# Reordering the query, key-norm and decay work of a hybrid decoder step

## The chip, the cores and the metric

The kernel runs on the 8 cores of one Trainium2 chip, each with its own share of the work. The metric is the device time of one execution, in microseconds (us): that of the slowest core. A core has a matrix engine (PE, TensorE), a vector engine (DVE, VectorE), an activation engine (ACT, ScalarE), a general one (POOL, GpSimd) and a queue engine (SP, SyncE) that issues most transfers. Engines run their own instruction streams in order and meet at semaphores only.

## The reference, cut to what matters

One step of a decoder layer with two branches, attention (A) and gated DeltaNet (B), for a prompt of 1024 tokens and for eight samples with paged caches. Here B's keys, its chunk system and the sample's scores matter.

```python
bq, bk, bv = split(short_conv(concat([bq, bk, bv])))       # causal, 4 taps, then silu
bq = l2(bq) * B_DK ** -0.5;  bk = l2(bk)                   # per head of 128
gc = cumsum(g)                                             # decays within a chunk
decay = exp(where(incl, gc[i] - gc[j], -inf))
lmat = where(strict, (k * beta) @ k.T * decay, 0)
sol = triangular_solve(lmat + eye, rhs)                    # unit lower
qk = where(incl, q @ k.T * decay, 0)
# sample: attention of one new token against 32 cached pages of 128 keys
s = einsum('nqhmd,nkhmd->nhmqk', q, k) * A_DH ** -0.5
```

## The kernel before, in words

Activations lie on the chip with features on the partitions (hT, xhi and xlo). Weights come in chunks of 512 columns, named BK, AQ, BQ, BV, AV, AK, AZ, ...; each chunk has eight units of 128 input rows, 256 KB each. SyncE loads units into a ring of six slots, `wraw`, in the order of their numbers; a slot is loaded again when its unit has been used. For the prompt's large products ScalarE copies a unit to `whi` (`weights_hi`, L585) and GpSimd subtracts it from the raw one to `wlo` (`weights_lo`, L349), and TensorE makes three products of each pair (L1378). A `sample_unit` (L1371) multiplies the sample's column by the same raw unit.

B's keys and values are made feature-major in eight feature blocks `features(f)`, f = 0 to 3 from BK and 4 to 7 from BV. Each passes VectorE's `conv`: `evac` (L889), three taps (`conv_taps`, L896) and a silu (`conv_silu`, L905), with ScalarE's `tap3` (L607) ahead of the taps and `tanh` (L614) ahead of the silu. Blocks 0 to 2 are computed together, then the gate products (`bba`, L1496), block 3, this core's own 128 query tokens of A (AQ, L1514), the gate sums, and its own queries of B (BQ, L1529). From AQ come the rotated queries (`rotate_a`, `rotate_b`, L918 to L925) and from the sample's row the vector `qB`, broadcast over all partitions. `eg4` is a small matrix of the sample's decay for a broadcast by TensorE.

In blocks 4 and 5, per chunk c of 128 tokens, stand `keys_token_major(c)` (four transposes, L1401, and running sums, L1430) and `gram(c)` (L1442). ScalarE squares the transposed keys (L669) and makes the decay matrix LT[c] (L672, L675). VectorE reduces the squares (`key_norms`, L1057), GpSimd takes the inverse root (L501) and masks LT[c] (L503), and VectorE's `system(c)` (L1065 to L1074) scales the Gram product into LT[c]. Each `gram` waits for the `system` before it, as there is one PSUM bank. When all eight are done, their diagonal blocks go through DRAM to `BN`, and VectorE inverts 32-row blocks in 31 steps, `invert(j)` (L1100, L1101), between `conv(5)` to `conv(7)` and `scores(g)` (L1052).

The scores: GpSimd gathers pages (L472) into a ring of two and multiplies them by `qB` (`score(g)`, L493), into `prod` or, for some g, `t2s`; VectorE reduces the product. A product into `prod` waits until the last one there is reduced. There are sixteen. GpSimd's order is: gather two, split BV, eight masks, four scores, split AV, twelve scores. After the last inversion step VectorE scales the query matrix QK (L1126, `qk_done`), for which TensorE waits in the middle of value tile 6 (running sums at L1430); then come lifting products (L1588 to L1597), key tiles and the scan.

The order of all this is that of the code, engine by engine; no planner decides it.

## Time and profile before

| | |
|---|---|
| runs, median (lowest to highest) | 537.77 us (536.65 to 539.52), 3 runs |
| the profiled execution | 537.37 us |
| its span on the slowest core, core 5 | 535.8 us |
| spans of all cores | 523.9 to 535.8 us |
| PE busy | 447.2 us (83%) |
| DVE / ACT / POOL busy | 292.9 / 190.4 / 217.5 us |
| chain that ended last | PE 52%, DMA 13%, POOL 10%, DVE 10%, issue 8%, ACT 4% |

The profile shows one execution on its slowest core. Times are from the span's start. "Busy" is an average over stages with different limits; the bracket behind a row is the time its engine was idle before it and what ended that.

### The profile page before, as it was taken

The numbers are of one execution on the slowest core, as the hardware profiler recorded it, in microseconds if no ns is written. First come the engines' busy times: TensorE is split into PE (matmuls) and PEld (weight loads), VectorE is DVE, ScalarE is ACT, GpSimd is POOL, SyncE is SP. The second block draws the span as 40 slices with busy tenths as digits, with TensorE's granted clock in tenths as the row PEclk, the third lists the DMA queues.
The fourth block names the chain that finished last, engine by engine and source line by source line (L and its number), as shares of the span: only waits on it lengthen the run. The fifth ranks groups of instructions, "written<-read, shape, count | busy, mean of one in ns | idle before, by whom it ended". The sixth has DMA issues, their size and how long they took to land.

```text
span 535.8 us, 10068 instructions; the slowest of 8 cores (523.9 to 535.8 us)
## 1 busy us (share of the span) xinstructions
PE 447.2 (83%) x3643; PEld 317.4 (59%) x3643; DVE 292.9 (55%) x537; ACT 190.4 (36%) x375; POOL 217.5 (41%) x162
## 2 busy tenths in 40 slices
PE   0999899698999379942978999999685777998997
PEld 0777665577886247832657888886441354456454
DVE  2972577347877777655300786564182756776121
ACT  3930443464411424410374132114232445563010
POOL 0001001674752387874053224347393647565000
PEclk9999999998999879985987999999886979899999
DMA  7761016731141163433232303444518767735001
GB/s 178 238 196 59 23 33 188 213 124 17 17 122 40 46 150 119 119 118 118 42 74 78 106 1 119 139 138 143 135 61 174 206 189 232 265 106 198 35 2 41
DMA packets 32816, 61.62 MB, mean 115 GB/s; under 512 B 11640, under 2 KB 12032, under 8 KB 32384
## 3 DMA queue, kind: packets, MB, share of 16 engines
q1 hardware_dynamic: 28160, 44.20, 29.0%
q0 software_dynamic: 4608, 16.78, 10.0%
q8 instruction: 30, 0.49, 0.4%
q14 instruction: 18, 0.15, 0.1%
HBM read 58.31 MB, written 2.67 MB: 114 GB/s over the span
## 4 chain that ended last, share of the span: by engine, by line
PE 52%; DMA 13%; POOL 10%; DVE 10%; issue 8%; ACT 4%; SPq 2%; DVEq 0%; ACTq 0%; POOLq 0%
PE ps L1378 23%; DMA wraw<-in_w_chunks 7%; POOL prod L493 5%; PE ps L1371 4%; POOL wlo L349 4%; PE ps L1867 3%; PE ps L1846 3%; DVE sc L1052 3%; PE ps L1401 2%; PE ps L1529 2%; SPq L360 2%; DMA big<-in_xT 2%; DMA pages<-in_cache_v,ridx 2%; PE ps L1514 2%; PE ps L1672 1%
## 5 line engine op out<-in xcount | busy, mean ns | idle before, releaser
L349 POOL TENSOR_TENSOR wlo<-wraw,whi 128x512 fp32r<-128x512 f32 x72 | 99.3, 1407 | 78.7 <-ACT whi L585 78.6
L1378 PE MATMUL ps<-whi,xhi 128*128 128x512 f32 x176 | 81.3, 462 | 9.9 <-POOL wlo L349 9.9
L460 POOL TENSOR_TENSOR sm<-sm,half 128x8 f32<-128x8 f32 (+3 forms) x18 | 22.9, 1276 | 121.8 <-DVE sm L914 69.3
L1378 PE MATMUL ps<-wlo,xhi 128*128 128x512 f32 x176 | 71.5, 406 | 0.0
L1378 PE MATMUL ps<-whi,xlo 128*128 128x512 f32 x176 | 71.3, 405 | 0.0
L1378 PE MATMUL ps<-xhi,whi 128*128 128x512 f32 x128 | 54.2, 424 | 8.1 <-DVE wlo L349 8.1
L1371 PE MATMUL ps<-wraw,xcol 128*1 128x128 f32 x768 | 39.3, 282 | 25.8 <-DMA wraw<-in_w_chunks 24.9
L585 ACT ACTIVATE whi<-wraw 128x512 fp32r<-128x512 f32 x72 | 42.5, 626 | 46.0 <-PE ps L1371 45.8
L1378 PEld LDWEIGHTS ps<-whi,xhi 128*128 128x128 f32 x176 | 34.4, 195 | 31.0 <-issue 27.0
L1378 PE MATMUL ps<-xhi,wlo 128*128 128x512 f32 x128 | 51.4, 402 | 0.0
L1378 PE MATMUL ps<-xlo,whi 128*128 128x512 f32 x128 | 51.2, 400 | 0.0
L1371 PEld LDWEIGHTS ps<-wraw,xcol 128*1 128x1 f32 x768 | 11.1, 81 | 62.1 <-issue 60.8
L1378 PEld LDWEIGHTS ps<-wlo,xhi 128*128 128x128 f32 x176 | 34.5, 196 | 8.3
L1378 PEld LDWEIGHTS ps<-whi,xlo 128*128 128x128 f32 x176 | 34.8, 198 | 4.2 <-issue 0.2
L896 DVE SCALAR_TENSOR_TENSOR big<-vmem,cst,big 128x1024 f32<-128x1024 f32 x24 | 32.5, 1353 | 7.9 <-ACT utail L608 6.1
L1378 PEld LDWEIGHTS ps<-xhi,whi 128*128 128x128 f32 x128 | 25.0, 195 | 15.7 <-issue 11.3
L493 POOL TENSOR_TENSOR prod<-pages,qB 128x1024 f32<-128x1024 f32 x12 | 29.6, 2465 | 7.4 <-DVE sc L1052 7.2
L1165 DVE SCALAR_TENSOR_TENSOR t2s<-ps,egn,big 128x128 f32<-128x128 f32 x32 | 9.0, 344 | 39.2 <-PE ps L1642 39.2
L1378 PEld LDWEIGHTS ps<-xlo,whi 128*128 128x128 f32 x128 | 24.9, 194 | 5.7
L1378 PEld LDWEIGHTS ps<-xhi,wlo 128*128 128x128 f32 x128 | 25.0, 195 | 4.4
L472 POOL DMA_INDIRECT pages<-in_cache_v,ridx x16 | 15.7, 984 | 27.0 <-PE ps L1672 23.9
L1430 PE MATMUL ps<-cst,gb 128*128 128x128 f32 x72 | 10.6, 294 | 18.1 <-DVE sm L1129 17.7
(358 smaller groups left out, 814.8 us busy)
## 6 DMA issues: line engine op xcount, KB each, us to landing
wraw<-in_w_chunks SPq DMA_DIRECT2D x96, 256.0 KB, 4.0
big<-in_xT SPq DMA_DIRECT2D x8, 512.0 KB, 8.9
big<-in_w_out SPq DMA_DIRECT2D x2, 2048.0 KB, 9.9
big<-in_w_up_b SPq DMA_DIRECT2D x1, 2048.0 KB, 10.4
xmem<-in_w_up_a SPq DMA_DIRECT2D x1, 2048.0 KB, 10.9
ld_dram<-big SPq DMA_DIRECT2D x32, 16.0 KB, 1.5
kwork<-ld_dram SPq DMA_DIRECT2D x1, 512.0 KB, 4.1
xd_dram<-kwork SPq DMA_DIRECT2D x1, 512.0 KB, 3.1
```

Source lines behind the costliest of these rows:

```text
L349: ops.tensor_tensor(wlo[:, k, :], raw(n, k), whi[:, k, :].bitcast(F32), ALU.subtract).then_inc(s[lo_signal(n)[0]], 1)
L360: sp.dma_start(dst, src).then_inc(s[name], 16)
L460: return nc.gpsimd.tensor_tensor(dst, src, n, ALU.pow).then_inc(signalled(signal), 1)
L472: nc.gpsimd.indirect_dma_start(pages[:, g % PAGE_RING, :], None, a[name], bass.IndirectOffsetOnAxis(ap=ridx[:, g:g + 1], axis=0)).then_inc ...
L493: nc.gpsimd.tensor_tensor(products(g).rearrange("p (a n) -> p a n", a=TPR), pages[:, g % PAGE_RING, :].rearrange("p (a n) -> p a n", a=TPR ...
L585: nc.scalar.activation(whi[:, k, :], raw(n, k), ACT.Copy).then_inc(s["whi_ready"], 1)
L896: ins = V.scalar_tensor_tensor(yv, ub[:, f % 2, tap:tap + SEQ], convw[:, AH + f, tap:tap + 1], yv, ALU.mult, ALU.add)
L1052: V.tensor_reduce(sc[:, TPR * g:TPR * g + TPR, :].rearrange("p a e -> p (a e)"), products(g).rearrange("p (e d) -> p e d", d=DH), AX_X, AL ...
L1371: ins = T.matmul(ps[32 * g:32 * g + 1, 7, 0:HD], xcol[:, k:k + 1], raw(n, k)[:, g * HD:(g + 1) * HD], start=(k == 0), stop=(k == KD - 1), ...
L1378: ins = T.matmul(dst, left[u], right[v], start=first and i == 0, stop=last and i == 2, **more)
L1846: ins = T.matmul(bank((2, 0)[m] + i), src[:, k, :], w[:, k, i, :], start=(k == 0), stop=(k == AH - 1))
L1867: ins = T.matmul(bank(i), yT[:, k * P:(k + 1) * P], wout[:, k, i * W:(i + 1) * W], start=(k == 0), stop=(k == KD - 1))
```

## The change

It moves work between places and changes four things beside the order:

- AQ's products follow the gate products at once; block 3 comes behind them, with the gate sums inside. Behind block 3 stand the broadcast of `eg4`, that of the sample query, and BQ, between whose units two running sums and the transposes of the rotated queries are put.
- BQ's weights have a buffer of their own, `bqraw`, in the room of the first half of hT, loaded in four transfers when the gate products are done. The own tokens `xo` lie in three tiles that are used later.
- Key norms: instead of transposed keys, ScalarE squares them feature-major, head by head (`key_squares`), and TensorE sums by products with one column of ones (`key_sums`). One power over 32 columns and one `key_scales` serve all chunks.
- `decays(c)` is apart from the norms; two are made before block 4. `gram` alternates between two banks. `query_silu` is ahead of system 4, its tanh behind all decay matrices.
- Decay blocks are stored in 8 transfers instead of 32. GpSimd gathers as soon as the sample norm is done, makes score 0 between the parts of BV, and six more before it splits AV. VectorE's reductions and inversion steps are interleaved anew; scores 14 and 15 are reduced behind the last step.

```diff
-SCORED = 4
+SCORED = 7
-SCORE_STEPS = (10, 12, 14, 15, 17, 18, 20, 21, 23, 24, 26, 28)
+SCORE_STEPS = (10, 13, 16, 19, 22, 25, 28)
...
-        weights(KD, unit(AV, WRING))
-
-        for c in range(NT):
-            sp.wait_ge(s["lt_done"], c + 1)
+        weights(KD, unit(AQ, WRING))
+        sp.wait_ge(*once("bba_mm"))
+        sp.wait_ge(*once("xo_ready"))
+        for i in range(4):
+            load(bqraw[:, 2 * i:2 * i + 2], a["w_chunks"][BQ, :, 2 * i:2 * i + 2, :], f"bq_in{i}")
+        weights(unit(AQ, WRING), unit(AV, WRING))
...
-        po.wait_ge(*once("sq_done"))
-        po.wait_ge(s["q_ready"], AH)
         for g in range(PAGE_RING):
             gather("cache_k", g, None, 0)
-        for k in range(KD):
+        for k in range(RIDING):
             weights_lo(po, nc.gpsimd, BV, k)
-        for c in range(NT):
+        score(0)
+        for k in range(RIDING, KD):
+            weights_lo(po, nc.gpsimd, BV, k)
+        for c in range(4):
             mask(c)
-        for g in range(SCORED):
+        po.wait_ge(*once("k2mean"))
+        power(rk[:].rearrange("p c h -> p (c h)"), mk[:].rearrange("p c h -> p (c h)"), half[:, 0:NT * AH], "k2rs")
+        for c in range(4, NT):
+            mask(c)
+        for g in range(1, SCORED):
             score(g)
...
+        key_scales()
         for c in range(NT):
-            if c < OWN:
-                key_norms(c + 1)
             system(c)
-            if c == 1:
-                query_conv()
-            if c == 4:
+            if c == 3:
                 query_silu()
...
+        for j in range(7, 31):
             if j in SCORE_STEPS:
                 scores(SCORED + SCORE_STEPS.index(j))
             invert(j)
+        scores(14)
+        scores(15)
...
+        def key_sums(h):
+
+            pe.wait_ge(s["ksq_ready"], h + 1)
+            if h == 0:
+                pe.wait_ge(*once("uq_evac"))
+            for c in range(NT):
+                ins = T.matmul(ps[:, 5, c * AH + h:c * AH + h + 1], ksq[h % 2][:, tile(c)], ones[:, 0:1], start=(h == 0 and c == 0), stop=True,
+                               skip_group_check=True)
...
-        features(4, {1: [(egB_read, 0), (keys_token_major, 0)], 2: [(keys_token_major, 1), (gram, 0)], 3: [(keys_token_major, 2), (gram, 1)],
-                     4: [(keys_token_major, 3), (gram, 2)], 5: [(keys_token_major, 4), (gram, 3)], 6: [(keys_token_major, 5), (gram, 4)],
-                     7: [(keys_token_major, 6), (gram, 5)]})
-        features(5, {0: [(keys_token_major, 7), (gram, 6)], 1: [(gram, 7)]})
+        features(4, {0: [(decays, 2), (key_sums, 3)], 1: [(decays, 3)], 2: [(gram, 0), (decays, 4)], 3: [(gram, 1)],
+                     4: [(decays, 5), (gram, 2)], 5: [(gram, 3)], 6: [(decays, 6), (gram, 4)], 7: [(gram, 5)]})
+        features(5, {0: [(decays, 7), (gram, 6)], 2: [(gram, 7)]})
```

Where the order moves, at three places. GpSimd before, from the gathers to the first masks (`wlo` is a weight subtraction, `rk` the inverse root of a key norm, `big` the decay matrix):

```order
L472 DMA pages<-in_cache_k,ridx 128x1024 x2
L349 TENSOR_TENSOR wlo<-wraw,whi 128x512 x8
L501 TENSOR_TENSOR rk<-mk,half 128x4
L503 TENSOR_TENSOR big<-big,cst 128x512
L501 TENSOR_TENSOR rk<-mk,half 128x4
L503 TENSOR_TENSOR big<-big,cst 128x512
```

The same place now (L484 is a power, L526 a mask, L518 a score product):

```order
L496 DMA pages<-in_cache_k,ridx 128x1024 x2
L366 TENSOR_TENSOR wlo<-wraw,whi 128x512 x6
L518 TENSOR_TENSOR prod<-pages,qB 128x1024
L496 DMA pages<-in_cache_k,ridx 128x1024
L366 TENSOR_TENSOR wlo<-wraw,whi 128x512 x2
L526 TENSOR_TENSOR big<-big,cst 128x512 x4
L484 TENSOR_TENSOR rk<-mk,half 128x32
L526 TENSOR_TENSOR big<-big,cst 128x512 x4
```

One score product went between the subtractions, and eight powers of four columns became one of 32 behind the fourth mask.

TensorE before, ahead of block 4 (rows with xhi; L1371 are sample units, L1540 the sample query's broadcast, L1545 that of eg4):

```order
L1529 MATMUL ps<-pages,wraw 128x131 x4
L1371 MATMUL ps<-wraw,xcol 1x128 x28
L1540 MATMUL ps<-srow,early 128x128 x4
L1401 MATMUL ps<-early,kwork 128x128 x4
L1545 MATMUL ps<-sm,ones 128x4
L1378 MATMUL ps<-xhi,whi 128x512
```

From the end of block 3 to the second BQ unit, now (L1594 is eg4's broadcast, L1597 the sample query's, L1503 a running sum, L1605 BQ):

```order
L1445 MATMUL ps<-xlo,whi 128x512
L1594 MATMUL ps<-sm,ones 128x4
L1597 MATMUL ps<-srow,early 128x128 x4
L1605 MATMUL ps<-QK,big 128x131 x4
L1438 MATMUL ps<-big,xcol 1x128 x4
L1605 MATMUL ps<-QK,big 128x131 x4
L1438 MATMUL ps<-big,xcol 1x128 x4
L1503 MATMUL ps<-cst,gb 128x128 x4
```

Both broadcasts stand ahead of BQ now, and all of BQ is behind them.

VectorE before, at the end of the systems (L1065 to L1074 are one system, L889 and L896 belong to block 4):

```order
L1066 TENSOR_TENSOR mk<-mk,rk 128x4
L1067 TENSOR_TENSOR s2<-s2,gb 128x4
L1068 TENSOR_TENSOR s2e<-s2,exal 128x4
L1071 COPY QK<-big 128x512
L1074 SCALAR_TENSOR_TENSOR big<-ps,s2,big 128x128 x4
L889 TENSOR_TENSOR vmem<-ps,vmem 128x1024
L896 SCALAR_TENSOR_TENSOR big<-vmem,cst,big 128x1024 x3
```

VectorE now, from the key scales to the taps of block 4 (L1112 is the scaling of a system, L1001 `query_silu`, L1094 a score's reduction):

```order
L1100 SCALAR_TENSOR_TENSOR s2<-rk 128x32
L1101 TENSOR_TENSOR mk<-mk,rk 128x32
L1102 TENSOR_TENSOR s2<-s2,gb 128x32
L1103 TENSOR_TENSOR s2e<-s2,exal 128x32
L1112 SCALAR_TENSOR_TENSOR big<-ps,s2,big 128x128 x16
L1001 SCALAR_TENSOR_TENSOR q2T<-t2s,q2T 128x512
L1112 SCALAR_TENSOR_TENSOR big<-ps,s2,big 128x128 x12
L1109 COPY QK<-big 128x512
L1112 SCALAR_TENSOR_TENSOR big<-ps,s2,big 128x128 x4
L935 TENSOR_TENSOR vmem<-ps,vmem 128x1024
L1094 TENSOR_REDUCE sc<-prod 128x16
L942 SCALAR_TENSOR_TENSOR big<-vmem,cst,big 128x1024 x3
```

The scales of all chunks are made once, the silu of the queries stands between systems 3 and 4, and a score's reduction between block 4's evacuation and its taps.

## Rows read from the trace of the kernel before

**Rows 1.** The spans of the cores, with their granted TensorE clock.
```profile
core 5: 535.8 us, clock 0.936
```

**Rows 2.** TensorE in time: start, us, operation, count [idle before, what ended it].
```profile
107.14 0.40 PE L1371 MATMUL ps<-wraw,xcol 128*1 128x128 f32 x8 [1.21 <-DMA wraw<-in_w_chunks]
...
143.50 1.13 PE L1442 MATMUL ps<-big 128*128 128x128 f32 x8 [0.20 <-DVE big L1074]
...
251.40 2.05 PE L1430 MATMUL ps<-cst,gb 128*128 128x128 f32 x8 [17.75 <-DVE sm L1129]
...
261.97 0.18 PE L1588 MATMUL ps<-kwork,big 32*32 32x32 f32 x1 [0.41 <-DVE pages L1134]
```

**Rows 3.** VectorE: two rows in time, then groups from 147.9 to 251.3 (busy | idle).
```profile
147.15 1.12 DVE L1074 SCALAR_TENSOR_TENSOR big<-ps,s,big 128x128 f32<-128x128 f32 x4 [0.17 <-DVE QK L1071]
...
178.25 4.06 DVE L896 SCALAR_TENSOR_TENSOR big<-vmem,cst,big 128x1024 f32<-128x1024 f32 x3 [1.44 <-ACT utail L608]
...
L896 DVE SCALAR_TENSOR_TENSOR big<-vmem,cst,big 128x1024 f32<-128x1024 f32 x12 | 17.1, 1422 | 6.6 <-ACT utail L608 5.8
L1052 DVE TENSOR_REDUCE sc<-prod 128x16 f32<-128x1024 f32 x12 | 14.6, 1219 | 13.2 <-POOL prod L493 12.7 <-DVE kwork L1101 0.5
...
L905 DVE SCALAR_TENSOR_TENSOR big<-vmem,big 128x1024 f32<-128x1024 f32 x4 | 5.7, 1426 | 5.3 <-ACT vmem L614 5.3
...
L1052 DVE TENSOR_REDUCE sc<-t2s 128x16 f32<-128x1024 f32 x4 | 4.9, 1217 | 2.0 <-POOL t2s L493 1.8 <-DVE kwork L1101 0.2
```

**Rows 4.** TensorE and ScalarE in time, and TensorE's granted clock from 128 to 130.
```profile
48.61 1.95 PE L1488 MATMUL ps<-ones,vmem 128*128 128x1 f32 x16
...
58.23 3.64 PE L1496 MATMUL ps<-big,cst 128*8 128x256 f32 x64 [1.13 <-ACT vmem L601]
...
74.91 1.02 PE L1514 MATMUL ps<-wraw,pages 128*128 128x512 f32 x2
...
86.58 1.14 PE L1529 MATMUL ps<-pages,wraw 128*128 128x131 f32 x8
...
127.87 1.73 PE L1442 MATMUL ps<-big 128*128 128x128 f32 x8 [2.44 <-DVE big L1074]
...
73.33 1.28 ACT L614 ACT_TABLE_LOAD   x1 [1.84 <-DVE big L896]
...
128.00:130.00 2.00, 2.00 (x10) 0.55 0.16 25
```

**Rows 5.** Stretches, all engines busy, then granted clock, DMA share, GB/s.
```profile
8.00:16.00 8.00, 2.29 (x6) 1.84 (x7) 3.40 (x4) 5.38 (x7) 0.00 (x0) 1.00 1.01 317
...
76.00:86.00 10.00, 10.00 (x79) 2.93 (x72) 8.37 (x8) 2.67 (x5) 0.00 (x0) 1.00 0.58 164
```

**Rows 6.** VectorE and GpSimd in time: the rotations, alone and shared, and three other meetings.
```profile
96.07 0.69 DVE L918 TENSOR_TENSOR kwork<-kwork,sm 128x512 f32<-128x512 f32 x1
...
98.93 0.15 DVE L1039 TENSOR_TENSOR sm<-sm 128x1 f32<-128x1 f32 x1
...
391.54 1.71 DVE L918 TENSOR_TENSOR kwork<-kwork,sm 128x512 f32<-128x512 f32 x1 [1.92 <-POOL sm L460]
393.36 1.60 DVE L919 TENSOR_TENSOR kwork<-kwork,cosk 128x512 f32<-128x512 f32 x1
...
397.89 1.57 DVE L925 TENSOR_TENSOR kwork<-kwork 128x512 f32<-128x512 f32 x1
...
144.03 2.23 DVE L1066 TENSOR_TENSOR mk<-mk,rk 128x4 f32<-128x4 f32 x1
...
193.09 5.72 DVE L896 SCALAR_TENSOR_TENSOR big<-vmem,cst,big 128x1024 f32<-128x1024 f32 x3 [1.44 <-ACT utail L608]
...
193.65 4.07 POOL L349 TENSOR_TENSOR wlo<-wraw,whi 128x512 fp32r<-128x512 f32 x2 [1.51 <-ACT whi L585]
```

**Rows 7.** GpSimd in time: powers of eight and of four columns.
```profile
50.98 1.65 POOL L460 TENSOR_TENSOR sm<-sm,half 128x8 f32<-128x8 f32 x1 [44.41 <-DVE sm L994]
...
113.50 1.03 POOL L501 TENSOR_TENSOR rk<-mk,half 128x4 f32<-128x4 f32 x1 [0.53 <-DVE mk L1060]
```

More of the change, by code:

```diff
@@ L675, in keys_token_major @@
             nc.scalar.activation(LT[:, c], LT[:, c], ACT.Exp, scale=-1.0).then_inc(s["dm_ready"], 1)
-        for c in range(NT):
-            keys_token_major(c)
-            if c == 3:
-                act.wait_ge(*once("qconv_done"))
-                nc.scalar.activation(h3(qth), q2T[:], ACT.Tanh, scale=0.5).then_inc(once("qth_ready")[0], 1)
+        spread(0)
+        spread(1)
+        tap3(0)
+        act.wait_ge(*once("rs_ready"))
+        sample_row(BK)
+        tap3(1)
+        tanh(0)
@@ new lines, in _ @@
+        tap3(3)
+        decays(0)
+        act.wait_ge(*once("qT_mm"))
+        nc.scalar.activation(qT[:], hbank(0), ACT.Copy).then_inc(once("qT_ready")[0], 1)
+        key_squares(0)
+        key_squares(1)
+        decays(1)
+        tanh(3)
+        sample_row(BQ)
+        key_squares(2)
+        weights_hi(BV, RIDING, KD)
+        key_squares(3)
+        act.wait_ge(*once("uq_evac"))
+        nc.scalar.activation(utail[:, 0:AH, :], uq[:, :, P:P + PAD], ACT.Copy)
+        for h in range(AH):
+            ins = nc.scalar.activation(q2T[:, h, :], uq[:, h, PAD:PAD + P], ACT.Copy, scale=convw[:, h, 3:4])
@@ L682, in _ @@
+        ins.then_inc(once("q_tap3")[0], 1)
+        for c in range(2, NT):
+            decays(c)
+            if c == 4:
+                sample_row(BV)
+        act.wait_ge(*once("qconv_done"))
+        nc.scalar.activation(h3(qth), q2T[:], ACT.Tanh, scale=0.5).then_inc(once("qth_ready")[0], 1)
         tap3(4)
@@ L1028, in _ @@
         sample_norm(AQ, "sqmean_ready")
[L1029 to L1032 removed]
+        conv_silu(2)
         dve.wait_ge(*once("sqrs_ready"))
@@ L1041, in _ @@
         V.scalar_tensor_tensor(combm[:, ROWS], comb[:, 1], lam_t[:, 5:6], comb[:, 0], ALU.mult, ALU.add)
-        dve.wait_ge(s["q_ready"], AH)
-        for i in range(2):
-            rows = ps[:, 2 + i, 0:2 * OWNX].rearrange("p (h n) -> p h n", h=2)
-            ins = V.tensor_tensor(uq[:, 2 * i:2 * i + 2, :], rows, each(rstdB[:, SEQ - OWNX:], 2), ALU.mult)
-        ins.then_inc(once("uq_evac")[0], 1)
+        dve.wait_ge(*once("exal"))
+        V.tensor_scalar(egn[:], eg[:], -1.0, None, ALU.mult)
+        V.tensor_scalar(nbeta, gb[:, NT, 0:1], -1.0, None, ALU.mult)
+        V.tensor_scalar(eg4, rowsel, seg, None, ALU.mult).then_inc(once("eg4_ready")[0], 1)
         dve.wait_ge(*once("egB_mm"))
         V.tensor_copy(egB, ps[:, 6, 96:100]).then_inc(s["egB_evac"], 1)
+        evac(3)
         def scores(g):
@@ L1105, in invert @@
                 ins.then_inc(once("x_inv")[0], 1)
+        scores(3)
+        evac(5)
         invert_start()
-        for j in range(31):
-            if j == 1:
-                conv(5)
-                scores(1)
-            if j == 3:
-                scores(2)
-            if j == 4:
-                conv(6)
-                scores(3)
-            if j == 9:
-                conv(7)
+        conv_taps(5)
+        scores(4)
+        conv_silu(5)
+        invert(0)
+        invert(1)
+        evac(6)
+        invert(2)
+        conv_taps(6)
+        scores(5)
+        conv_silu(6)
+        invert(3)
+        invert(4)
+        scores(6)
+        evac(7)
+        invert(5)
+        conv_taps(7)
+        invert(6)
+        conv_silu(7)
+        for j in range(7, 31):
             if j in SCORE_STEPS:
```

327 lines of the change are left out of this document (172 added, 155 removed).

## The prediction

> **What bounds the kernel now.** First the spans of the cores: core 5 is the slowest, 535.8 us [rows 1]; the execution took 537.37 us, 1.6 us around it, and the median of the runs is 537.77, so I sum against 537.4. Next TensorE's stretch between blocks AQ and AV. It waits little before feature block 4: a last DMA wait of 1.21 us ahead of the sample unit at 107.14, after which the block starts at 107.5. The last Gram product starts at 143.50. Then comes the largest hole, 17.75 us in front of 251.40, ended by VectorE's work after the inversion; 10.6 us later the lifting products start (261.97) after a wait of only 0.41 us [rows 2]. So everything behind 251.4 hangs on VectorE finishing the query matrix, and what the change is worth is how much earlier or later that point comes. The chain on VectorE runs from the last `system` (147.15) to `qk_done` (251.3), 103 us. Its table by groups shows 12.7 + 1.8 us of idle time that GpSimd's score products ended and 5.8 + 5.3 us that ScalarE's tap and tanh ended; the rest is mostly work [rows 3].
>
> **The change part by part.** I walk the new order with the durations of before and note five points.
>
> *Point 1, end of the AQ block.* Spreading rstd earlier removes the wait of 1.13 us before the gate products at 58.23 [rows 4], so they start near 57.0. They take 4.9 us, then eight AQ units of 1.39 us (the pitch of the rows at 74.91 and 76.19) and two transposes: 73.3. But the BQ weights, 2 MB, are now issued when the gate products end (61.9), on SyncE's queue ahead of AQ's units 6 and 7. At the 317 GB/s of the opening stretch they need 6.6 us, at the 164 GB/s of the weights loads around 80 us 12.8 [rows 5]. Those 164 are a gated demand, not a limit, so I stay near 317: unit 6 is late by 1.2 us and AQ ends at 74.5 (bounds 73.3 and 80).
>
> *Point 2, the wait for the sample decay.* Block 3 (10.9 us) and the gate sums (0.7) end at 86.1. TensorE then waits for `eg4_ready`, which stands on VectorE behind the rotation of the queries. VectorE: AQ's evacuation on ScalarE 1.3 after 74.5, the means and the sample norm 1.7, the silu of block 2 behind a table load of 1.28 [rows 4] and a tanh 1.06, the sample rotation 1.6: it stands at 81.9. The five rotation operations take 2.9 us alone (96.07 to 98.93 [rows 6]) and some 0.7 of small ones follow: 85.5, which TensorE would not notice. However GpSimd, which today waits for the queries before it gathers, now gathers at once (2.7 us) and starts six weight subtractions at 81.8. What that does is in the trace: from 391.54 on the same five operations beside subtractions take 1.71, 1.60, ... 1.57 us, 7.8 us in all [rows 6]. So 81.9 + 7.9 = 89.8, the small ones beside the sixth subtraction 2.3, `eg4` at 92.1: TensorE idles 6.0 us (bounds 0 and 7).
>
> What the rows show is that such operations pass one at a time: two taps, two subtractions and a product near 193 take turns, and a 4-element product of 0.16 us lasts 2.23 while GpSimd's product runs [rows 6]. The Trainium skill says the same as a rule (SBUF — State Buffer, Who interferes with whom): an instruction of VectorE with two SBUF inputs and a GpSimd instruction that reads SBUF take an exclusive lock, for the whole instruction, and the one that comes second blocks. By that rule, which the trace bears out, this change is worse than its instruction counts say; priced by busy time alone the sum would come out 20 us lower.
>
> *Point 3, start of block 4.* The egB product and the broadcast of the sample query 1.1, eight BQ units of 1.42 (86.58 to 87.98 [rows 4]), two running sums of 0.9 and the transposes 0.45: 14.8. After a hole of 2.44 us TensorE was granted 0.55 of its full clock, about its lower level of 1.2 GHz, and the Gram product behind it took 1.73 us instead of 1.06 [rows 4]; four microseconds at that level cost 1.8. Then six sample units with the row's evacuation 2.3. The key norms are new on TensorE: a one-column product over eight tiles is the form of the row at 48.61, 1.95 us busy and 1.8 to the next [rows 4]; three of them stand here, 5.4. 92.1 + 14.8 + 1.8 + 2.3 + 5.4 = 116.4. Block 4 starts 8.9 us later than today. That costs also the transposes that go: eight of 0.44 leave blocks 4 and 5, against 1.8 for the fourth head.
>
> *Point 4, the last system.* From there to the last Gram product: eleven feature units of 1.39, 15.3; two sample units 0.7; six running sums and eight Gram products of 0.9 to 1.0, 13.3; the fourth key sum 1.8: 31.1. Two waits are new. All of `system` now waits for one power over 32 columns. Four columns take 1.03 us and eight 1.65 [rows 7], 0.155 a column, so 32 are 5.4 (bounds: 1.65, if columns cost nothing more, and 8.2, eight of today's). It stands behind mask 3: running sum 3, ScalarE 1.8, mask 1.28, power 5.4, scales and a system 3.2 make 11.7, TensorE has 7.3 of work there, and Gram 2 waits 4.4. Second, `query_silu` is moved ahead of system 4, while its tanh now stands behind decay matrix 7. ScalarE 1.9, tanh 0.6, silu 1.5, system 1.1 and the handovers: Gram 6 waits 5.8, and nothing covers it, since VectorE, too, stands there. Each hole is followed by the lower clock, 1.7 each. 31.1 + 4.4 + 5.8 + 3.4 = 44.7, and 1.3 for the last system: 162.4, where today it is 148.2. TensorE's hole today, 2.44, is in that figure.
>
> *Point 5, `qk_done`.* The stores of the decay blocks (8 instead of 32) hide behind VectorE's work as now. VectorE's 103.1 us change so. One score reduction went ahead: -1.2. Between conv, inversion and scores the waits for ScalarE are mostly filled by other work: 11.1 becomes 2. Of the 14.5 for GpSimd's products 3.8 stay: scores 14 and 15 are behind the inversion, and their product (2.4) can't start before score 14 is reduced, as prod is one buffer. But the products and subtractions now fall on the taps and silus: two-input operations with both in SBUF. Four taps are passed by a product or a subtraction twice (2.2 each block: one product of 2.25 or two subtractions of 1.1), three silus by a product (2.2, 1.1, 1.0): 13.0, of which before has 2.5 (5.72 instead of 4.06 for the taps at 193.09, and the silu after it [rows 6]). 103.1 - 1.2 - 9.1 - 10.7 + 10.5 = 92.6. 162.4 + 92.6 = 255.0.
>
> Today that point is 251.3. Value tiles take 31 us from the last silu (near 217) and are done at 248, so they don't set it; lifting needs the inverse, ready at about 249 + 11.8 = 260, before TensorE comes there (265). Behind it nothing is changed in order, so the 3.7 us reach the end: 537.4 + 3.7 = **541 us**.
>
> **The rivals.** *The port does not bite* (faster). If VectorE keeps passing its queued operations before GpSimd's, or the two miss each other, point 2 loses 6.0 and its 1.8 of clock, point 5 its 13.0: 520 us. For it: today's taps at 178.25 ran in 4.06 beside no GpSimd work [rows 3], and phases shift. Against: GpSimd is queued at both places. It decides once more than about 8 of those 21 us are gone: then the change is faster by over 0.5%. By the skill's further rule in the same section, that issue order decides who blocks, a VectorE operation that issues first holds GpSimd instead; with both queues full that still gives turns.
>
> *The new holes are smaller* (no change): the power near its lower bound (-3.8), or the clock not falling after holes of 4 to 6 us, as on some stretches (-5): 533 to 539.
>
> *The BQ load is in the way* (slower still): at 164 GB/s AQ's last units come 5.5 us later and the whole walk shifts; a start of block 4 at 122: 547.
>
> *The change does what it says but elsewhere*: decay matrices first would help only if ScalarE were late; today it isn't, so no case of its own.
>
> **How the numbers follow.** Forecast 541 (536 to 546): 0.48. Port rival, 516 to 534: 0.25. Smaller holes, 533 to 540: 0.14. Late BQ load, 545 to 552: 0.13. A measurement of this kernel tells about 0.5% from no change, 535.1 to 540.5. Above it lie two thirds of the forecast's case (0.32) and the last rival (0.13): slower 0.45. Below it lie the port rival and a fifth of the smaller holes (0.03): faster 0.28. The rest, 0.16 of the forecast's case and 0.11 of the smaller holes: same 0.27. The range that leaves out 2 in 10 is 524 to 549.
>
> **What would show it.** Right: the rotation operations at 1.5 us each with six subtractions beside them and a hole of 4 to 6 us on TensorE behind block 3; block 4 starting at 114 to 118; two holes of over 4 us inside blocks 4 and 5, ended by VectorE; the power at 5 to 6 us; taps and silus lengthened to 2.1 us where products run; `qk_done` at 252 to 258. Wrong: block 4 at 108 or less, or taps at 1.28 throughout, would make it faster; a wait for wraw in AQ of over 3 us would make it slower than I say.

## The result, and the profile after

The changed kernel took 553.24 us (median of 4 runs, 549.04 to 557.27), the kernel before beside it 538.64 (536.65 to 541.23): a ratio of 1.027, with a 95% interval of 1.021 to 1.033. A second series on another chip, further down, gave 1.034. In some executions the cores of one die run longer at a lower clock, or the whole takes over 1.5% more than the kernel's fastest; the times given here are medians of all executions, the ratios are of the others alone, so the two need not match to the last figure. The forecast was 541 us. So the sign was right, but 3.7 us were forecast and 14.6 came; 553 lies outside the range.

The cores of the profiled execution lie further apart than before, 538.3 to 553.5 us against 523.9 to 535.8 [rows 1]. Core 5, on whose rows the prediction was worked out, is one of the fast ones in this execution:

```profile
core 2: 553.5 us, clock 0.901
core 3: 538.3 us, clock 0.911
...
core 5: 540.2 us, clock 0.918
```

I read core 2 as the slowest, core 5 beside it, and for comparisons between kernels the median of all eight cores. Each entry but the last is the start of an instruction in the profiled execution, in us:

| median of eight cores | before | after | after minus before |
|---|---|---|---|
| sample decay column `eg4` made | 92.3 | 96.1 | +3.8 |
| last Gram product | 144.1 | 171.0 | +26.9 |
| last `system` | 147.7 | 172.1 | +24.4 |
| query matrix (`qk_done`) | 250.7 | 267.4 | +16.7 |
| first product of the scan | 293.8 | 311.2 | +17.4 |
| last product of the scan | 379.8 | 397.1 | +17.3 |
| mean span of the cores | 529.4 | 545.2 | +15.8 |

The whole loss is there before `qk_done`; behind it nothing of note is lost or won back, as the prediction assumed. The stretch from the last system to `qk_done` did get shorter, by 8 us, and that is all that the change gains. TensorE's stretch ahead of it lost 24, of which the prediction had 14 (162.4 against 148.2 on core 5).

TensorE of core 2 in time, ahead of block 4, answers to [rows 2, 4]:

```profile
74.77 1.43 PE L1582 MATMUL ps<-wraw,srow 128*128 128x512 f32 x2 [3.07 <-DMA wraw<-in_w_chunks]
...
76.67 2.08 PE L1582 MATMUL ps<-wraw,srow 128*128 128x512 f32 x2
...
97.64 0.56 PE L1594 MATMUL ps<-sm,ones 128*128 128x4 f32 x2 [6.67 <-DVE sm L1087]
...
116.86 7.77 PE L1497 MATMUL ps<-ones,kwork 128*128 128x1 f32 x48
...
124.49 0.77 PE L1445 MATMUL ps<-xhi,whi 128*128 128x512 f32 x1
...
128.90 3.41 PE L1497 MATMUL ps<-ones,kwork 128*128 128x1 f32 x16
...
150.37 1.94 PE L1514 MATMUL ps<-big 128*128 128x128 f32 x8 [4.93 <-DVE big L1112]
...
168.19 2.04 PE L1514 MATMUL ps<-big 128*128 128x128 f32 x8 [5.09 <-DVE big L1112]
```

Five things are to be read. AQ's unit 6 waits 3.07 us for its weights, and the products behind it take 2.08 instead of 1.12: the granted clock from 76.6 to 79 was 0.54. TensorE stands 6.67 us for `eg4`. Three heads of key norms take 7.77 us at L1497 and the fourth, inside block 4, 3.41. Two Gram products wait 5 us each. The stretches of the key norms with TensorE's granted clock (columns: stretch, length, busy PE, PEld, DVE, ACT, POOL, clock, DMA share, GB/s):

```profile
112.00:116.80 4.80, 4.06 (x80) 3.05 (x79) 1.90 (x3) 1.90 (x3) 0.00 (x0) 1.00 0.00 0
116.80:119.80 3.00, 3.00 (x34) 2.94 (x27) 0.00 (x0) 0.90 (x1) 0.00 (x0) 1.00 0.61 188
119.80:124.60 4.80, 4.80 (x25) 4.80 (x24) 0.00 (x0) 3.64 (x9) 3.66 (x3) 0.50 0.66 215
124.60:128.90 4.30, 4.30 (x16) 3.72 (x15) 0.00 (x0) 0.00 (x0) 1.30 (x2) 0.50 0.00 0
128.90:132.40 3.50, 3.50 (x21) 3.43 (x24) 0.00 (x0) 1.77 (x5) 1.19 (x1) 0.50 0.00 0
```

TensorE has no hole there, its busy column is full, and yet its clock falls to 0.50, the 1.2 GHz level, while the one-column products run, and stays there for 12.6 us. On core 5 it fell later, so that the same 24 products took 5.52 us and the cost came on the feature units behind them:

```profile
115.38 5.52 PE L1497 MATMUL ps<-ones,kwork 128*128 128x1 f32 x48
...
116.00:120.00 4.00, 4.00 (x38) 4.00 (x38) 0.00 (x0) 1.80 (x3) 0.00 (x0) 1.00 0.69 193
120.00:124.00 4.00, 4.00 (x18) 3.43 (x18) 0.00 (x0) 2.74 (x7) 3.99 (x4) 0.60 0.63 197
```

VectorE and GpSimd of core 2 at the rotation of the queries (compare [rows 6]):

```profile
86.98 0.69 DVE L965 TENSOR_TENSOR kwork<-kwork,qtab 128x512 f32<-128x512 f32 x1
87.59 7.83 DVE L969 TENSOR_TENSOR kwork<-kwork,qtab 128x256 f32<-128x256 f32 x1
95.35 0.41 DVE L970 TENSOR_TENSOR kwork<-kwork,qtab 128x256 f32<-128x256 f32 x1
...
87.72 7.42 POOL L366 TENSOR_TENSOR wlo<-wraw,whi 128x512 fp32r<-128x512 f32 x6
```

One operation, of 0.42 us when alone, spans all six subtractions; on the eight cores it takes 7.83 to 7.85 us. Here they don't take turns.

GpSimd, then VectorE, in block 4 on core 2 (the power answers to [rows 7]):

```profile
139.31 1.27 POOL L526 TENSOR_TENSOR big<-big,cst 128x512 f32<-128x512 f32 x1 [6.83 <-ACT big L665]
140.54 5.45 POOL L484 TENSOR_TENSOR rk<-mk,half 128x32 f32<-128x32 f32 x1
...
165.68 1.32 DVE L1001 SCALAR_TENSOR_TENSOR q2T<-t2s,q2T 128x512 f32<-128x512 f32 x1 [9.09 <-ACT t2s L724]
```

Mask 3 waits for its decay matrix, the power stands behind it, and later VectorE waits 9.09 us for the tanh that is behind all eight decay matrices. Last, VectorE's groups from 176 to 273, which answer to [rows 3]:

```profile
L942 DVE SCALAR_TENSOR_TENSOR big<-vmem,cst,big 128x1024 f32<-128x1024 f32 x12 | 23.4, 1952 | 3.0 <-ACT utail L640 2.0 <-DVE kwork L1142 0.2
L1094 DVE TENSOR_REDUCE sc<-prod 128x16 f32<-128x1024 f32 x13 | 15.8, 1217 | 5.5 <-POOL prod L518 4.5 <-DVE kwork L1149 1.0
L1148 DVE TENSOR_TENSOR ps<-ps,kwork 128x31 f32<-128x31 f32 (+15 forms) x31 | 10.7, 345 | 2.2 <-DVE kwork L1149 0.5
...
L951 DVE SCALAR_TENSOR_TENSOR big<-vmem,big 128x1024 f32<-128x1024 f32 x4 | 10.1, 2518 | 1.2 <-ACT vmem L646 1.2
```

Waiting for products went from 12.7 + 1.8 to 4.5 us, for taps and tanh from 11.1 to 3.2. Taps and silus, in turn, grew from 22.8 to 33.5 us of busy time. The inversion's steps, which have one operand in PSUM, take what they took before: 10.7 us for the 31 products in both.

### The profile page after: what moved, and what is told of

The parts are those of the page before. It is cut to its first block, busy times and chain, and to the rows that moved or that the text cites. A ratio compares the mean times of both kernels' runs of the same rounds, so it can differ in the third digit from the quotient of the medians.

```text
span 553.5 us, 10000 instructions; the slowest of 8 cores (538.3 to 553.5 us)
## 1 busy us (share of the span) xinstructions
PE 472.7 (85%) x3675; PEld 339.9 (61%) x3675; DVE 302.1 (55%) x496; ACT 189.6 (34%) x371; POOL 219.4 (40%) x155
## 4 chain that ended last, share of the span: by engine, by line
PE 56%; DVE 17%; DMA 8%; issue 6%; POOL 6%; ACT 4%; SPq 2%; DVEq 0%; ACTq 0%; POOLq 0%
PE ps L1445 24%; DMA wraw<-in_w_chunks 5%; DVE big L942 4%; PE ps L1438 4%; PE ps L1941 3%; PE ps L1920 3%; PE ps L1497 2%; DVE sc L1094 2%; POOL prod L518 2%; SPq L377 2%; PE ps L1503 2%; DVE kwork L969 2%; DVE big L951 2%; PE ps L1605 2%; DMA big<-in_xT 2%
## 5 line engine op out<-in xcount | busy, mean ns | idle before, releaser
L366 POOL TENSOR_TENSOR wlo<-wraw,whi 128x512 fp32r<-128x512 f32 x72 | 101.5, 1436 | 87.1 <-ACT whi L617 87.0
L1445 PE MATMUL ps<-whi,xhi 128*128 128x512 f32 x176 | 82.9, 471 | 9.5 <-POOL wlo L366 9.4
L1445 PE MATMUL ps<-whi,xlo 128*128 128x512 f32 x176 | 73.1, 415 | 0.0
L484 POOL TENSOR_TENSOR sm<-sm,half 128x8 f32<-128x8 f32 (+3 forms) x18 | 24.0, 1336 | 109.0 <-DVE sm L960 64.8
L1445 PE MATMUL ps<-xhi,whi 128*128 128x512 f32 x128 | 57.0, 446 | 8.6 <-DVE wlo L366 8.6
L617 ACT ACTIVATE whi<-wraw 128x512 fp32r<-128x512 f32 x72 | 42.9, 626 | 36.8 <-PE ps L1438 35.0
L1445 PE MATMUL ps<-xhi,wlo 128*128 128x512 f32 x128 | 53.1, 415 | 0.0
L1445 PE MATMUL ps<-xlo,whi 128*128 128x512 f32 x128 | 53.1, 415 | 0.0
L1438 PE MATMUL ps<-wraw,xcol 128*1 128x128 f32 x704 | 36.2, 286 | 17.9 <-DMA wraw<-in_w_chunks 16.8
L518 POOL TENSOR_TENSOR prod<-pages,qB 128x1024 f32<-128x1024 f32 x14 | 33.8, 2417 | 26.6 <-DVE sc L1094 20.7
L942 DVE SCALAR_TENSOR_TENSOR big<-vmem,cst,big 128x1024 f32<-128x1024 f32 x24 | 39.9, 1662 | 6.3 <-ACT utail L640 4.3
L1445 PEld LDWEIGHTS ps<-xhi,whi 128*128 128x128 f32 x128 | 26.2, 204 | 16.9 <-issue 12.3
L496 POOL DMA_INDIRECT pages<-in_cache_k,ridx x16 | 17.4, 1091 | 11.8 <-POOL prod L518 7.0
```

The costliest lines, as they stand in the source:

```text
L366: ops.tensor_tensor(wlo[:, k, :], raw(n, k), whi[:, k, :].bitcast(F32), ALU.subtract).then_inc(s[lo_signal(n)[0]], 1)
L484: return nc.gpsimd.tensor_tensor(dst, src, n, ALU.pow).then_inc(signalled(signal), 1)
L496: nc.gpsimd.indirect_dma_start(pages[:, g % PAGE_RING, :], None, a[name], bass.IndirectOffsetOnAxis(ap=ridx[:, g:g + 1], axis=0)).then_inc ...
L518: nc.gpsimd.tensor_tensor(products(g).rearrange("p (a n) -> p a n", a=TPR), pages[:, g % PAGE_RING, :].rearrange("p (a n) -> p a n", a=TPR ...
L617: nc.scalar.activation(whi[:, k, :], raw(n, k), ACT.Copy).then_inc(s["whi_ready"], 1)
L942: ins = V.scalar_tensor_tensor(yv, ub[:, f % 2, tap:tap + SEQ], convw[:, AH + f, tap:tap + 1], yv, ALU.mult, ALU.add)
```

## The experiments

Each was run beside the kernel before on the same chip; the ratio is to that. Milestones are medians over the cores, as in the table above.

**The key norms mixed into block 4.** Is it the run of one-column products that costs the clock, or the hole before it?

```diff
-        for h in range(3):
-            key_sums(h)
-        features(4, {0: [(decays, 2), (key_sums, 3)], 1: [(decays, 3)], 2: [(gram, 0), (decays, 4)],
+        key_sums(0)
+        features(4, {0: [(key_sums, 1), (decays, 2)], 1: [(key_sums, 2), (decays, 3)], 2: [(key_sums, 3), (gram, 0), (decays, 4)],
```

> Edit: one head of key norms (eight one-column products) stays ahead of feature block 4, the other three stand behind its first, second and third unit. Nothing else moves. Theory A: TensorE's granted clock falls because a run of one-column products stands there alone (0.69 and then 0.50 in the changed kernel's rows); mixed with feature units it stays near full, so the 32 products take about 7.7 us instead of 11.1, the units beside them 1.4 us instead of 2.8, and the last system comes 5 to 6 us earlier on core 2 (3 on the cores whose clock fell less): 1.027 becomes 1.016 to 1.020 of the kernel before. Rival B: the clock falls because of the hole ahead of the query block, wherever the products stand; then nothing moves by more than 1 us and the ratio stays at 1.025 to 1.029.

Measured: 547.43 us, 1.023 (1.014 to 1.032). The last system comes at 165.9 where the changed kernel has 172.1, though AQ ended 0.7 later in this run, and the scan begins 9.5 us earlier. From the first key-norm product to the last system the eight cores take 47.1 to 50.4 us, where they took 53.5 to 59.9 in the changed kernel and 53.4 to 57.1 in its second execution. The stretch that had fallen to 0.50, on core 2:

```profile
113.00:118.00 5.00, 5.00 (x44) 4.39 (x43) 0.00 (x0) 4.23 (x12) 4.55 (x4) 1.00 0.65 221
118.00:124.00 6.00, 6.00 (x52) 5.39 (x53) 0.09 (x1) 2.45 (x7) 2.96 (x3) 1.00 0.20 53
```

The same 32 products, and the clock stays at full. Rival B falls: the hole ahead of the query block is still there (from AQ's last product to `eg4` 19.6 us, as in the changed kernel). The ratio alone would not decide it, since its interval takes in both theories; the clock and the milestones agree with A. Not separated is what part the six sample units have that stand directly ahead of the norms (from 115.44 on core 2 of the changed kernel): shown is a run of small products, of which the 24 with one column are the larger part.

**The B query load behind AQ's loads.**

```diff
-        weights(KD, unit(AQ, WRING))
+        weights(KD, unit(AQ, WRING) + 2)
...
-        weights(unit(AQ, WRING), unit(AV, WRING))
+        weights(unit(AQ, WRING) + 2, unit(AV, WRING))
```

> Edit: the 2 MB load of the B query weights is issued behind the loads of AQ's units 6 and 7, not ahead of them. Theory A: the wait of 3.07 us for AQ's unit 6 goes and with it the low clock behind it (1 us); the load still lands some 15 us before its first use at 98. Everything up to the last system moves 4 us earlier: 1.019 to 1.021. Rival B: the two loads are late for a reason of their own (issue behind the release of their ring slot), and the wait stays at 2 us or more: 1.025 or above.

Measured: 553.94 us, 1.033 (1.022 to 1.045). The wait is gone: units 6 and 7 of AQ follow at a pitch of 1.39 us on core 2, AQ ends 3.6 us earlier by the median core, and `eg4` is made at 93.0 instead of 96.1. But the last system comes at 170.5, 1.6 us earlier, and the scan ends at 397.2, as in the changed kernel. Expectation A held for the wait and failed for the time. Part of the 3 us went into the clock. Core 2 behind the start of block 4 (120.7), in the columns from above:

```profile
121.00:133.00 12.00, 12.00 (x50) 10.39 (x51) 3.52 (x13) 2.10 (x7) 3.28 (x3) 0.50 0.07 22
```

So it was on five of the eight cores, and they take 51.1 to 53.0 us from there to the last system, the other three 47.6 to 48.8. In the changed kernel three cores had this clock, in its second execution none. Why it falls on one core and not on another no run shows, and the last system of the changed kernel itself differs by 3.6 us between two executions.

**The subtractions held until `eg4` is made.**

```diff
+        po.wait_ge(*once("eg4_ready"))
         for k in range(RIDING):
             weights_lo(po, nc.gpsimd, BV, k)
```

> Edit: GpSimd's first weight subtraction for feature block 4 waits until VectorE has made the sample decay column (behind the rotation of the queries). Theory A: the rotation's third operation lasted 7.83 us because six subtractions standing ready on GpSimd kept VectorE out one after the other; alone it takes 0.6, the rotation 2.9 in all, the hole on TensorE ahead of the query block shrinks from 6.7 to 1 or 2 us and the clock behind it stays up: the last system 5 to 7 us earlier, 1.013 to 1.018. The subtractions (9.6 us and a score product) end before block 4 needs them. Rival B: VectorE would have been late anyway, behind small operations and waits for ScalarE: the hole stays above 5 us, 1.025 or above. Rival C: the subtractions now come late and block 4 or its masks wait for them: a new wait for GpSimd of 3 us or more in block 4.

Measured: 542.81 us, 1.017 (1.006 to 1.028). VectorE of core 2:

```profile
79.53 0.69 DVE L966 TENSOR_TENSOR kwork<-kwork,qtab 128x512 f32<-128x512 f32 x1
80.15 0.42 DVE L970 TENSOR_TENSOR kwork<-kwork,qtab 128x256 f32<-128x256 f32 x1
80.48 0.42 DVE L971 TENSOR_TENSOR kwork<-kwork,qtab 128x256 f32<-128x256 f32 x1
```

`eg4` is made at 82.42 there, and TensorE passes from block 3 to the broadcast at 83.28 with no wait at all. By the median core `eg4` comes 7.7 us earlier, the last system 8.6 (5 to 7 were expected), the scan 11.6. Block 4 doesn't wait for GpSimd: rival C doesn't occur. The query block now runs at a clock of 1.00 on all cores, and yet the clock falls at the key norms or right behind them on all eight, most on cores 2 and 6. Core 2, whose block 4 starts at 105.8:

```profile
106.00:118.00 12.00, 12.00 (x51) 10.39 (x51) 3.52 (x13) 3.00 (x10) 4.76 (x4) 0.50 0.09 27
```

This, too, speaks against the hole as the cause of the fall at the norms.

**Half of them held.** Turns, or the whole queue first?

```diff
         for k in range(RIDING):
+            if k == 3:
+                po.wait_ge(*once("eg4_ready"))
             weights_lo(po, nc.gpsimd, BV, k)
```

> Edit of the changed kernel: three of the six first weight subtractions go ahead of the decay column, three are held until it is made. It tells how VectorE's rotation is kept out. My prediction's picture (turns): each of three or four rotation operations lasts 1.5 to 1.7 us, none over 2. Theory A of the trace (GpSimd's queue is run down first): one operation of the rotation lasts 3.7 to 4.1 us, three times 1.24 and its own part, and the others 0.4 to 0.7, as one of 7.83 us stood beside six. The time then moves by about half of the edit that holds all six.

Measured, on core 2 (VectorE, then GpSimd):

```profile
81.70 0.69 DVE L967 TENSOR_TENSOR kwork<-kwork,qtab 128x512 f32<-128x512 f32 x1
82.31 4.19 DVE L971 TENSOR_TENSOR kwork<-kwork,qtab 128x256 f32<-128x256 f32 x1
86.42 0.41 DVE L972 TENSOR_TENSOR kwork<-kwork,qtab 128x256 f32<-128x256 f32 x1
...
82.44 3.77 POOL L366 TENSOR_TENSOR wlo<-wraw,whi 128x512 fp32r<-128x512 f32 x3
```

3.77 for three subtractions and 0.42 of its own: 4.19, a little over the 3.7 to 4.1 expected, and 4.17 to 4.19 on all eight cores. For this meeting the picture of turns is out. Its time (557.2 us, two runs only) says nothing about the gain; from AQ's last product to `eg4` the median core took 15.8 us, where all six give 19.6 and none 12.0.

**Tanh and power earlier.**

```diff
-        for c in range(4):
+        for c in range(3):
             mask(c)
         po.wait_ge(*once("k2mean"))
         power(...)
-        for c in range(4, NT):
+        for c in range(3, NT):
...
             if c == 4:
+                act.wait_ge(*once("qconv_done"))
+                nc.scalar.activation(h3(qth), q2T[:], ACT.Tanh, scale=0.5).then_inc(once("qth_ready")[0], 1)
                 sample_row(BV)
-        act.wait_ge(*once("qconv_done"))
-        nc.scalar.activation(h3(qth), q2T[:], ACT.Tanh, scale=0.5).then_inc(once("qth_ready")[0], 1)
```

> Two edits, each with a hole of its own to be read. The query's tanh stands behind decay matrix 4 on ScalarE instead of 7; the power over 32 columns stands ahead of mask 3 on GpSimd instead of behind it. Theory A: the waits ahead of Gram product 6 (5.1 us) and Gram product 2 (4.9) each fall to 1 us or less, the low clock behind them goes, and since nothing on VectorE from the last system on depends on them otherwise, the end comes 8 to 10 us earlier: 1.008 to 1.012. Rival B: the holes only move (mask 3 now waits for the power, decay 5 for the tanh): the last system less than 4 us earlier, 1.020 or above. Rival C: the last system does come 8 us earlier, but the query matrix does not, as VectorE then waits longer for ScalarE and GpSimd behind it.

Measured: 542.5 us, 1.0095 (1.0045 to 1.014). Gram 2 on core 2 waits 0.48 us and Gram 6 not at all:

```profile
134.79 1.13 PE L1514 MATMUL ps<-big 128*128 128x128 f32 x8 [0.48 <-DVE big L1112]
...
145.78 1.06 PE L1514 MATMUL ps<-big 128*128 128x128 f32 x8
```

The last system comes 14.7 us earlier by the median core (157.4), of which 1.6 were there at AQ already; the two holes are 10.0, and the 3.1 that are left have the size of the low clock behind them. VectorE's stretch behind stays 95.4 us long, so A stands and B and C fall.

**The changed kernel again, four edits together, and three of them** (without the B query load).

> The changed kernel once more, beside the others of this call on the same chip, since cores of one execution differ by up to 15 us. Theory A: 1.027 again, with the median core's last system at 170 to 174 us and its scan beginning at 309 to 313. Rival B: the first figure owed something to its chip; then 1.018 or less.

> The changed kernel with all four edits together: key norms between units, B query load behind AQ's loads, subtractions held until the decay column, tanh and power earlier. By the median core each edit alone moved the start of the scan: norms 9.5 us earlier, subtractions 11.6, tanh and power 14.2, the load 2.7. Theory A: the four causes lie one behind the other on TensorE and add up but for what is counted twice (the runs' own AQ ends differed by 1 to 2 us): last system at 140 to 145 where the changed kernel has 172 and the kernel before 148, VectorE's stretch to the query matrix 95 as before, 235 to 240 in all, the scan begins at 278 to 284, the ratio 0.970 to 0.985. Rival B: with VectorE's work that early, GpSimd (subtractions and products, 18 us of every 25) or the loads become the bound behind the last system, the stretch grows to 100 or more, and the ratio stays at 0.99 to 1.00. Rival C: the held subtractions are late for block 4 once it begins at 105: a new wait of 3 to 5 us there.

> As the one with four edits, but the B query load stays where the change put it, ahead of AQ's units 6 and 7. Theory A: 3 us slower than the one with four. Rival B: as that edit alone moved the end by nothing (1.033 against 1.027, scan end at 397 both), the two are alike within 0.3%.

Measured: the changed kernel 552.63 us, 1.034 (1.028 to 1.040). Its last system is at 168.6 and its scan begins at 305.7, both earlier than the 170 to 174 and 309 to 313 expected, although the ratio is higher. Three edits: 532.66, 0.996 (0.992 to 0.9995). The four together took 540.13 us (531.99 to 543.90, eight executions, none of them fit for a ratio); the last system stands at 147.3 and the scan begins at 286.6, against 151.8 and 287.5 with three. So this pair doesn't tell whether the load is worth 3 us or nothing. Theory A's sum (140 to 145) was missed by 2 to 7 us, by a cause that none of the expectations named: mixed into block 4 the norms end two units later in it, so the power, on core 5 of the version with three edits, begins only at 120.98 and Gram 2 waits again, 4.9 us on each of the eight cores:

```profile
120.65 0.19 DVE L1125 TENSOR_SCALAR mk<-ps 128x32 f32<-128x32 f32 x1 [15.76 <-PE ps L1498]
120.75 3.64 DVE L995 SCALAR_TENSOR_TENSOR q2T<-t2s,cst,q2T 128x128 f32<-128x128 f32 x12
126.55 1.18 DVE L1101 SCALAR_TENSOR_TENSOR s<-rk 128x32 f32<-128x32 f32 x1 [2.15 <-POOL rk L484]
...
120.98 5.45 POOL L484 TENSOR_TENSOR rk<-mk,half 128x32 f32<-128x32 f32 x1 [3.75 <-DVE mk L1125]
...
131.88 2.05 PE L1515 MATMUL ps<-big 128*128 128x128 f32 x8 [4.92 <-DVE big L1113]
```

Two holes that have one cause each don't simply add up: taking one away can bring back the other.

**The power split.** So the power over 32 columns got in two parts, and the key scales with it:

```diff
-        power(rk[:].rearrange(...), mk[:].rearrange(...), half[:, 0:NT * AH], "k2rs")
+        power(rk[:, 0:2].rearrange(...), mk[:, 0:2].rearrange(...), half[:, 0:2 * AH], "k2rs")
+        power(rk[:, 2:NT].rearrange(...), mk[:, 2:NT].rearrange(...), half[:, 0:(NT - 2) * AH], "k2rs_b")
...
-        key_scales()
+        key_scales(slice(0, 2), "k2rs")
         for c in range(NT):
+            if c == 2:
+                key_scales(slice(2, NT), "k2rs_b")
             system(c)
...
```

> The kernel with three edits (norms between, subtractions held, tanh and power earlier) and a fourth: the power over 32 columns is split into one over 8 (tiles 0 and 1) and one over 24, and the key scales likewise, so that the first two systems don't wait for all 32. In the version without the split Gram product 2 still waits 4.9 us on every core, because mixing the norms in put them behind masks 0 to 2. Theory A: 8 columns take 1.65 us, 24 some 4.1; the scales of tiles 0 and 1 then run while the second power runs; the wait falls to 1 us or less, the low clock behind it (1.7) goes, the last system moves from 152 to 145 to 147, and the time to 0.983 to 0.988 of the kernel before. Rival B: the second power or the second set of scales (held by masks) takes the place of the wait at Gram product 4: last system at 150 or later, 0.992 to 0.997.

> The same with the B query load behind AQ's loads as well. Theory A: another 4 us at the last system (141 to 143) and 2 to 3 us at the end by the mean core. Rival B: the gain is given back at the weight loads behind the scan, as with that edit alone, whose scan ended where the changed kernel's does: the mean span is within 1 us of the one without it.

Measured: with three edits and the split 528.01 us, 0.983 (0.978 to 0.988); with the B query load moved too 525.84 us, 0.967 (0.960 to 0.973). The second ratio rests on three of eight executions, the three fastest; by the medians of all it is 0.979. Both beat the kernel before. No Gram product waits on any of the eight cores, and the last system stands at 147.2 and 141.9, where Theory A had 145 to 147 and 141 to 143.

The split also shows that the gains do add up once its hole is gone. The time from AQ's end to the last system leaves out that AQ ends differently from run to run:

| median of eight cores, us | AQ's end to the last system |
|---|---|
| changed kernel, two executions | 94.6 and 94.1 |
| norms between units | 88.1 |
| subtractions held | 86.1 |
| tanh and power earlier | 81.8 |
| these three together | 74.9 |
| the three and the split | 67.8 |

One by one they gain 26.3 to 27.8 in sum; all three with the split, 26.3 to 26.8. Whether the load is worth 1.6% or next to nothing stays open: the mean span of the cores is 517.1 and 519.3 in the profiled executions, and 517.0 and 516.0 over all of them, which is rival B's "within 1 us". The load's 5.3 us are still there at `qk_done` (242.8 and 237.5), but the scan begins only 1.6 earlier: from `qk_done` to the scan a core takes 42.1 to 43.2 us where the granted clock of that stretch is 0.75 to 0.81, and 45.6 to 46.0 where it is 0.72, which was so on three cores with the load moved and on one without (one more took 36.8 at 0.91).

**The score products cut short.** The kernel leaves out the sample's scores and clears two buffers at the start in their place. It prices the port between the last system and `qk_done`.

```diff
-            nc.gpsimd.tensor_tensor(products(g).rearrange(...), pages[:, g % PAGE_RING, :].rearrange(...), each(qB[:], TPR), ALU.mult)
+            nc.gpsimd.tensor_tensor(products(g)[:, 0:DH], pages[:, g % PAGE_RING, 0:DH], qB[:, 0:DH], ALU.mult)
...
+        V.memset(prod[:], 0.0)
+        V.memset(t2f, 0.0)
```

> Edit of the changed kernel: GpSimd's sixteen score products are made over 64 columns in place of 1024, so the decode scores are left out (two buffers are cleared at the start to stand in for them); everything that waits for them still does. It prices what they cost on VectorE. My step: taps and silus lose 13.0 us to GpSimd between the last system and the query matrix, most of it to products. Theory A: that stretch falls from 95 to 82 to 87 us, with taps at 4.1 to 5.2 us a block where subtractions alone are left. Rival B: the taps wait for something else (ScalarE, the feature blocks), the stretch stays above 91.

Measured: 538.43 us, 1.001 (0.996 to 1.007), and the stretch 82.0 us instead of 95.3. VectorE's groups on core 5 in that stretch, and two of its tap rows:

```profile
L943 DVE SCALAR_TENSOR_TENSOR big<-vmem,cst,big 128x1024 f32<-128x1024 f32 x12 | 18.7, 1561 | 3.0 <-ACT utail L639 2.0 <-DVE kwork L1143 0.2
L1095 DVE TENSOR_REDUCE sc<-prod 128x16 f32<-128x1024 f32 x12 | 14.6, 1216 | 1.2 <-DVE kwork L1150 1.2
...
L952 DVE SCALAR_TENSOR_TENSOR big<-vmem,big 128x1024 f32<-128x1024 f32 x4 | 5.3, 1330 | 1.2 <-ACT vmem L645 1.2
...
187.44 4.06 DVE L943 SCALAR_TENSOR_TENSOR big<-vmem,cst,big 128x1024 f32<-128x1024 f32 x3 [0.17 <-DVE kwork L1143]
...
198.17 5.75 DVE L943 SCALAR_TENSOR_TENSOR big<-vmem,cst,big 128x1024 f32<-128x1024 f32 x3 [0.93 <-ACT utail L639]
```

Without the products two of four tap groups run in the undisturbed 4.06 us of [rows 3], the other two meet subtractions and take 5.75 and 5.69, more than the 5.2 expected. Taps and silus take 24.0 us instead of 33.5: 9.5 of the 13.3 us are this, and the rest is near the 4.5 that were spent waiting for products.

## Why the prediction was wrong in size

By the prediction's own steps, ends and starts in us:

| step | predicted | core 5 | core 2 |
|---|---|---|---|
| 1: AQ block ends | 74.5 | 77.9 | 78.7 |
| 2: `eg4` made, TensorE idle | 92.1, 6.0 | 96.6, 5.83 | 97.5, 6.67 |
| 3: block 4 starts | 116.4 | 120.8 | 124.5 |
| 4: last system ends | 162.4 | 169.2 | 177.1 |
| 5: from there to `qk_done` | 92.6 | 95.3 | 95.2 |
| `qk_done` | 255.0 | 264.5 | 272.3 |

*Point 1 missed by 3.4 to 4.2 us.* The term that failed is "unit 6 is late by 1.2 us". It was late by 3.07 on core 2, 3.55 on core 5 and 1.22 on core 3. I had taken the 317 GB/s of the opening stretch. On core 2 all transfers together moved 199 to 302 GB/s from 66 to 74, the DMA engines busy throughout (share 0.94 to 1.03); on core 3 it was 318 to 389 from 62 to 70. And the low clock behind such a wait was counted at points 3 and 4 but not here. The bound, 80, held. The mark in my last paragraph, that a wait of over 3 us would make it slower than I say, was met on cores 2 and 5, but doesn't explain the time: moving the load removed the wait, so the cause of the wait is shown; that removing it speeds up the end is not.

*Point 2: the size was right, the mechanism half right.* The hole was put at 6.0 us and is 5.83, 6.67 and 6.74 on cores 5, 2 and 3. But the rotation isn't slowed to 1.5 us an operation: its first operations run free and one waits for the whole row of subtractions. From the start of the rotation to `eg4` both pictures give about the same, 10.2 us forecast and 11.3 measured (86.19 to 97.49). What they have in common, that the subtractions cost this hole, is shown by holding them.

The Trainium skill's rule that I leaned on (SBUF — State Buffer, Who interferes with whom) says that the port pair which VectorE shares with GpSimd is an exclusive lock; 7.83 us for a 0.42 us operation agrees. Its further sentence, that "issue order, not op shape, decides who blocks", I turned into turns, and that reading is not borne out: by the records VectorE's operation begins at 87.59, 0.13 us before the first subtraction, and is the one that waits, and three or six subtractions pass ahead of it. Turns do occur elsewhere: in the rows that I summed from, at 391.54 [rows 6], each operation passed one subtraction. What makes the two meetings differ no run here shows, so taking the one for the other was the unfounded step.

*Point 3: the one-column products were priced at full clock.* "5.4" for three heads is what core 5 shows, 5.52. What the sum lacked is that the clock falls in a run of such products. I had a row for the clock behind a hole and none for it in full work, and assumed that a busy TensorE keeps its clock. On core 2 the three heads took 7.77 us, the fourth 3.41 instead of 1.8, and the units between 125 and 132 ran at half clock. Mixed between units the clock stayed at 1.00 and the scan began 9.5 us earlier. From `eg4` to the end of the last system 70.3 us were forecast, the median core took 76.2, and with the norms mixed in 69.2. By the median core the last system ended 10.1 us later than forecast: 3.0 of that were there at AQ's end (point 1), 1.2 came by `eg4` (point 2), and 5.9 behind it. So this is the step that failed by most, though not on core 5, where the 6.8 us are 3.4 at AQ's end, 1.2 by `eg4` and 2.3 behind it. No rival of mine had it; the second rival even supposed a clock that falls less.

*Point 4: both waits were there as told,* 4.93 (said 4.4) and 5.09 (5.8), with the power at 5.45 (5.4), and both go when tanh and power are moved. From the start of block 4 to the last system it took 52.6 us on core 2 and 48.4 on core 5, said were 46.0; what is over on core 2 is the half clock left by point 3.

*Point 5 was right in its parts:* VectorE 95.3 us against 92.6. Of the port's 13.0 us, taps and silus show 33.5 minus 21.2 undisturbed (4 times 4.06, 4 times 1.23), 12.3. The idle part was set too low: 4.5 us for products and 3.2 for ScalarE, said were 3.8 and 2. Shortening the products took off 13.3.

*The end.* That the rest is unchanged held by the median core: 16.7 at `qk_done`, 15.8 in the mean span. But I summed on core 5, and the time is that of the slowest core. Core 5 lost 4.4 us at its end, close to my 3.7, although it was 13 us late at `qk_done`; core 2 lost 22.6. That closeness is luck. Before, core 5 took 157.4 us from the scan's last product to its end, where the other seven took 145.9 to 149.7, with two waits for weights of over 6 us each behind the scan (at 408.2 and 431.3); now it took 148.5. Nor is it always the same core that is slowest: in four executions of the changed kernel it was core 2, 4, 5 and 7. A sum on one core's trace stands for the chip only if the change moves all cores alike, and here DMA waits and clock falls came out differently on each.

So the loss of 24.4 us at the last system has three causes: counted from AQ's end, the edits that take them away gain 6.0 to 6.5 us (norms), 8.0 to 8.5 (subtractions) and 12.3 to 12.8 (tanh and power). The forecast had 7.8 for the second (6.0 and 1.8) and 13.6 for the third (4.4, 5.8 and 3.4), and nothing for the first. Against it stand 8 us gained behind the last system. That gain is real: without the three causes, and with the power split, the same new order is 1.7% faster than the kernel before, and 2.1 to 3.4% with the load moved as well.

## What to carry to other kernels

Price a block of small products by its effect on the clock too: if they can stand between large ones, put them there. Before work is moved so that GpSimd's queue is full earlier, ask which VectorE chain it now meets, and take as the bad case the whole queue against one operation, not only one instruction against each. When a per-chunk step becomes one for all chunks, its first user waits for all of it; split off what the first chunks need.
